# The first weight block is issued beside the first x tile

### What does this kernel compute?

```python
def rms_norm(x, g):
    y = x * rsqrt(mean(x * x, axis=-1) + 1e-6)
    return y * g

h = x                                        # (8, 2048, 1024)
u = rms_norm(h, norm_mix)
q_n, kc, vc, ks, vs, kw, vw, gate_n, q_f, k_f, v_f, f_l = split(u @ w_in)
o_n = nsa_attention(q_n, kc, vc, ks, vs, kw, vw, sigmoid(gate_n), ...)
#   three branches: compressed blocks (an MLP with cmp_w1, cmp_w2 over
#   32 tokens), the 16 selected blocks of 64, a window of 512
o_f = forgetting_attention(q_f, k_f, v_f, f_l + fox_f_bias)
g_a, g_b = split(sigmoid(u @ w_merge_gate + b_merge_gate))
h = h + (g_a * (o_n @ w_branch_nsa) + g_b * (o_f @ w_branch_fox)) @ w_out
v = rms_norm(h, norm_mlp)
h = h + square(relu(v @ w_up)) @ w_down
return rms_norm(h, norm_final)
```

### What was edited?

`W.pump(n=1)`, without `after`, stands behind the issue of the first x tile, and so ahead of GpSimd's fills; it issues `TM`. The call for two blocks then issues only `KV`. The call for `QN` waits for x tile 4 instead of 5.

```diff
         for i0 in range(NXS):
             x_tok.append(P.dma('sp', xs[i0], x_d[i0 * 128:(i0 + 1) * 128, :]))
             if i0 == 0:
+                W.pump(n=1)
                 P.dma('sp', prm[:, :], prm_d)
                 P.dma('sp', identb[:, :], cd['c_ident'])
@@
         W.pump(n=2, after=[x_tok[1]])
-        W.pump(n=3, after=[x_tok[5]])
+        W.pump(n=3, after=[x_tok[4]])
```

### What did one profiled run look like?

How to read it: one execution, slowest core, us unless ns; L and a number is a source line. 1 busy time by engine, 2 the same in 40 slices (tenths; PEclk the granted TensorE clock), 3 DMA queues, 4 the chain that set the end, 5 groups by cost and what they waited for, 6 DMA issues and landing times.

```text
span 1201.7 us, 25510 instructions; the slowest of 8 cores (1195.7 to 1201.9 us)
## 1 busy us (share of the span) xinstructions
PE 1148.5 (96%) x8991; PEld 629.0 (52%) x8991; DVE 619.9 (52%) x1306; ACT 631.7 (53%) x1264; POOL 67.6 (6%) x127
## 2 busy tenths in 40 slices
PE   3988988999999999999999999999999999999997
PEld 2555566676676666754444445444444444444443
DVE  2546667642434434333344366447565565747467
ACT  5655789999998999962222266430212112020354
POOL 0000223111110000000000000000000000000000
PEclk9989999999999999999999999999999999999999
DMA  9953040002020020442041040422211121111034
GB/s 217 235 102 61 7 70 19 3 2 40 3 39 5 4 37 20 107 140 79 11 71 36 1 89 1 88 40 49 53 36 35 35 36 36 36 35 36 1 117 164
DMA packets 18362, 65.91 MB, mean 55 GB/s; under 512 B 4320, under 2 KB 4704, under 8 KB 14016
## 3 DMA queue, kind: packets, MB, share of 16 engines
q0 software_dynamic: 4752, 34.61, 16.2%
q1 hardware_dynamic: 13488, 29.69, 8.0%
HBM read 90.30 MB, written 8.39 MB: 82 GB/s over the span
## 4 chain that ended last, share of the span: by engine, by line
PE 88%; DMA 4%; DVE 4%; issue 3%; ACT 1%; DVEq 0%; POOL 0%; ACTq 0%; SPq 0%
PE bank L327 88%; DMA RG<-x 4%; DVE RG L327 3%; ACT RG L327 1%; DVEq L167 0%; DVEq L160 0%; DVE uT L327 0%; POOL RG L327 0%; ACTq L167 0%; SPq L167 0%
## 5 line engine op out<-in xcount | busy, mean ns | idle before, releaser
L327 ACT ACTIVATE RG<-bank 128x512 bf16<-128x512 f32 (+3 forms) x888 | 460.6, 622 | 349.4 <-PE bank L327 344.8
L327 PE MATMUL bank<-uT,arena 128*128 128x512 bf16 x2048 | 491.0, 379 | 2.4 <-DMA arena<-wall 2.3
L327 PE MATMUL bank<-RG 128*128 128x65 bf16 (+8 forms) x3860 | 350.1, 228 | 16.7 <-DVE RG L327 13.5
L327 PEld LDWEIGHTS bank<-uT,arena 128*128 128x128 bf16 x2048 | 199.6, 98 | 215.5 <-issue 3.1
L327 DVE TENSOR_TENSOR RG<-RG,bank 128x512 f32<-128x512 f32 x320 | 218.8, 686 | 144.3 <-PE bank L327 140.9
L327 PE MATMUL bank<-arena,RG 128*128 128x512 bf16 x1280 | 279.5, 379 | 0.0
L327 PEld LDWEIGHTS bank<-RG 128*128 128x128 bf16 (+3 forms) x3860 | 205.1, 98 | 105.8 <-issue 23.9
L327 PEld LDWEIGHTS bank<-arena,RG 128*128 128x128 bf16 x1280 | 124.6, 98 | 148.3
L327 DVE TENSOR_TENSOR RG<-RG 128x512 bf16<-128x512 f32 (+3 forms) x203 | 120.4, 593 | 155.4 <-ACT RG L327 150.8
L327 ACT ACTIVATE RG<-RG 128x512 f32<-128x512 f32 (+3 forms) x149 | 86.5, 585 | 73.4 <-DVE RG L327 46.7
L327 DVE CAST RG<-bank 128x128 bf16<-128x128 f32 (+3 forms) x132 | 60.0, 457 | 89.3 <-PE bank L327 88.0
(11 more groups left out here) (34 smaller groups left out, 235.2 us busy)
## 6 DMA issues: line engine op xcount, KB each, us to landing
arena<-wall POOLq DMA_DIRECT2D x32, 1024.0 KB, 10.0
RG<-x SPq DMA_DIRECT2D x32, 512.0 KB, 13.6
out<-RG SPq DMA_DIRECT2D x32, 256.0 KB, 2.1
RG<-c_qx SPq DMA_DIRECT2D x8, 144.0 KB
RG<-wall POOLq DMA_DIRECT2D x1, 1024.0 KB, 13.5
RG<-RG SPq DMA_DIRECT2D x48, 4.0 KB, 1.8
RG<-c_kx SPq DMA_DIRECT2D x4, 144.0 KB
RG<-c_kx SPq DMA_DIRECT2D x8, 64.0 KB, 1.8
```

What stands on the lines that cost most here:

```text
L327: return P.emit(eng, lambda e, method=method, kw=kw: getattr(e, method)(**kw), ins, outs, inc)
```

### How fast was the old version?

| | |
|---|---|
| median of 3 runs | 1206.81 us (1202.4 to 1234.3) |
| the profiled execution | 1204.45 us |
| its span, slowest core | 1201.9 us (cores 1195.7 to 1201.9) |
| TensorE busy | 1148.5 us, 96% |
| ScalarE, VectorE, GpSimd busy | 631.7, 619.9, 67.6 us |
| chain that ended last, TensorE's share | 88% |
| chain, x tiles' share | 4% |
| x tile, issue to landing (median) | 13.6 us |
| weight block to `arena`, issue to landing (median) | 10.0 us |

### What happened to the run time?

The edit hardly moved the run time (-0.34%).

The changed kernel takes 1199.92 us against 1204.32 us in the same comparison: ratio 0.9966, 95% interval 0.9955 to 0.9977. In two later comparisons on a second chip the gain was smaller, 0.9987 (0.9977 to 0.9997) and 0.9990 (0.9979 to 1.0001); the sign is the same, but the second interval just includes 1. Every ratio leaves out the executions in which one die ran at a lower clock (here 1234.3 and 1279.7 us, both of the kernel before), the medians do not. TensorE's, VectorE's and ScalarE's instructions are the same as before, in the same order.

What follows compares the result with a forecast made beforehand. The prediction took the first 65 us as bound by transfers, not TensorE; 1206.8 us less about 1 us of idle DMA time gave 1205.8 us. It forecast 1205.5 us, 8 times in 10 between 1201 and 1211 us.

Steps and rivals of the forecast that it cites:

- starting value: The time of the kernel before from which the forecast subtracted its gain: 1206.8 us.
- the sum: Whole kernel: 1206.8 us less about 1 us of idle DMA time won gives 1205.8 us.
- the transfers bound the first 65 us: First 65 us: bound by transfers, not TensorE; DMA engines 88% busy from 5 to 10 us.
- the chain goes through the x tiles: Up to 64.28 us: waits go through x tiles, one issued at 31.35 us waited for 26.49 us; then TensorE alone.
- TensorE's early wait for TM (4.70 us): Before the first projection at 24.73 us: the weight-block wait ends on a path that isn't the last one.
- some 4 us earlier: TensorE's first projection, begun at 24.73 us before, can begin some 4 us earlier with TM issued near 2 us.
- this cost: At the start: x0 and tiles behind it share engines with TM and come later, costing early TensorE idle time, not bytes.
- The same transfers must still land before 64.28 us: Up to 64.28 us: no byte is added or removed, so only DMA time that stood idle is won, about 1 us.
- the 1 us for idle DMA time at the start: First 10 us: at most 0.6 us between 5 and 10 us, perhaps as much before, about 1 us together.
- a longer stretch at 0.53 and 2.4 us more: After 60 to 65 us: twice the low-clock stretch costs 2.4 us; with 1 us for later x tiles, about 1210 us.
- The way to more gain: At the start: the whole 4.7 us is kept as earlier weights leave the engines to the last x tiles, 1202 us.

### Why was the prediction wrong?

The forecast was 1205.5 us, within 1201 to 1211 us, that is about 1 us faster than the first median of before; the changed kernel took 1199.92 us, about 4 us less than the kernel before in the same comparison. The forecast lay 5.6 us too high. 2.5 us of this is its starting value: 1206.81 us was the median of only three executions, and the median of eight was 1204.32 us. Another 0.3 us has no term: the sum came to 1205.8 us and the forecast was 1205.5 us. The rest is the mechanism.

**The main cause.** The gain is x tile 11 landing ahead of a weight block (W1V, which the kernel issues near 43 us) instead of beside it. Beside weights the x queue moves 0.32 MB in 5 us, alone 0.97 MB in 3 us, so a tile caught there is some 6 us late. In the changed kernel the x queue had moved 6.45 MB by 45 us, before 6.03 MB. In the profiled executions ScalarE took up tile 11 at 56 us or later on five of eight cores before and on none after, and TensorE's third group of token-major projections began at 61.6 instead of 63.5 us in the mean. Delaying W1V alone, until x tile 11 had landed, with TM and all other issue conditions as before, gave as large a gain: ratio 0.9966 (0.9953 to 0.9980).

**Right:** the transfers bound the first 65 us, the chain goes through the x tiles, and TensorE's early wait for TM (4.70 us) isn't on the path that sets the end. That wait is gone, and the kernel was faster although the first projection didn't begin some 4 us earlier, as forecast, but later: on the slowest cores at 26.48 instead of 24.73 us, in the mean at 26.2 instead of 24.1 us. TM, issued first, held up the x tiles that this projection also needs. The forecast named this cost, but not that it would outweigh the gain.

**The step that failed:** "The same transfers must still land before 64.28 us", and so only idle DMA time could be won. The bytes are the same, but the last x tile that TensorE waits for needs only the bytes ahead of it. Beside it came weights that aren't needed yet: the first matmul that reads W1V begins at 92.79 us (core 5, before). The sum counted bytes where the order counted.

**The mis-sized term:** the 1 us for idle DMA time at the start. The share at 5 to 10 us did rise from 0.88 to 0.97 on the slowest cores (0.94 to 0.97 in the mean of all), but with the first weight block, TM, issued early and the block QN left waiting for tile 5 the kernel took 0.9995 and 1.0003 of the time before on two chips. That term is worth nothing that could be measured.

**Left out:** the second line of the diff. QN's wait for tile 4 instead of 5 was given no term. It does nothing alone (1.0004), but TM early pushes x tile 5 behind the block between them, KV; only with the condition moved do KV and QN then run back to back and leave 35 to 40 us nearly free of weights, 320 GB/s against 230 with TM early alone and 237 before. Measured side by side, the whole change had a mean span 1.0 us (+-0.5) below that of TM early alone.

**The clock, with the wrong sign.** The forecast feared a longer stretch at 0.53 and 2.4 us more. A granted clock of about one half is the 1.2 GHz level. TensorE's idle time ahead of tile 11's transposes, 2.74 us on four cores before, was 1.42 us or less on seven cores after, and the three cores that had run at the lower level there (third group of token-major projections 5.07 to 6.37 us instead of 4.08) ran at full clock. Part of this is luck: the slowest core of the changed kernel idled for 2.84 us and kept its clock (2.29 of the 3.36 us between the two slowest cores), and in two later executions of the changed kernel that were profiled one and three cores lost it. Filling that idle time of the old kernel with useless matmuls lowered the slowest core's span by 1.5 us (+-0.6) and left the mean where it was (-0.1 +-0.3), in part because the added work costs time on the cores that weren't idle. As the slowest of eight cores sets the time, a loss that strikes only two or three of them can count in full. The Trainium skill ("TensorE: Matmul & The Clock Gate", "HAM oscillation — how this bites in real kernels") tells of waits for data after which the next work starts at the lower clock; here that was so on three cores and not on a fourth after the same 2.74 us of idle time.

**The way to more gain** that the forecast named (earlier weights leave the engines to the last x tiles, 1202 us) was near the truth, but it was tied to TensorE's 4.7 us at the start, which have no part in it, and it was given too little room in the range.

**What stays open:** why the first comparison shows about 4 us and the two on the second chip 1.5 and 1.6 us. On the second chip the free stretch reached 275 to 280 GB/s instead of 320, and tile 12 was taken up at 58.2 and 59.4 us in the mean instead of 57.5 us; the runs don't show whether the chip makes the difference or the occasion. Not tried were letting ScalarE scale tile 11 before it waits for tile 12, and a later W1K without TM early. How the parameters and the identity matrix, now issued behind TM, act was not tried either.

### What carries over to other kernels?

Where transfers are the bound, don't sum bytes over the stretch: for the tile that is waited for last, list what is in transfer ahead of it and beside it, and move out what is needed later. Here the cheapest form was one condition, a weight block's issue held back by two tiles: alone it gave 0.9966, as much as the whole change at its best, and together with TM early 0.9975 on the chip on which the change gave 0.9987 and 0.9990. And on eight cores look at every core: a lost clock on three of them (5.07 to 6.37 us for work of 4.08 us) hardly shows in a mean over the cores, but can set the time.

### What did the runs show of the hardware?

- Here the queue with small packets lost against the one with large ones, though both advanced packet for packet: 87 packets with 0.32 MB beside 88 with 0.71 MB in 5 us. A DMA share near 1 says nothing of what the x tiles get: 246 and 338 GB/s stood at shares of 0.95 and 0.98.
- A weight block almost alone on the engines isn't fast: in the changed kernel, core 7, 5 to 10 us ran at a share of 0.97 and only 142 GB/s; 90.3% of the engines' time was TM's, with 0.63 MB written in 5 us.
- The length of the idle stretch alone doesn't settle the clock behind it: after the same 2.74 us of idle time ahead of tile 11's transposes, core 0 of the kernel before ran the 32 matmuls in 4.08 us, core 4 in 5.07 us, cores 2 and 5 in 6.37 us; core 7 of the changed kernel ran them in 4.08 us after 2.84 us. What decides it the runs don't show.
